# Two narrow projections in one tile, a decay computed a block earlier, first roundings among the gates, squares ahead of transfers

### What is the reference?

```
proj = rmsnorm(x) @ w_in      # split: hq hf hi hg | sz sxbc sdt(8) | gq gk gv gg glr(16) | lx lg | mg(4*1024)
ssd: dt = softplus(sdt + dt_bias)                        # sdt: 8 columns
gla: log_f = log_sigmoid(glr @ gla_gate_w + gla_gate_b) / 16   # glr: 16 columns; bcum = cumsum in chunks
branch_out = einsum('blnw,nwd->blnd', ys, w_branch)      # ys: the four branches' outputs
merged = sum_n sigmoid(mg)_n * branch_out_n
attention layer 2: q = rotate(norm(x @ w..)), k = rotate(norm(..)), attend
```

### What does the change do?

Five edits. (1) The 16 columns of glr are loaded beside the 8 of dt, and one projection of 48 rows makes both; ScalarE copies rows 32 to 48 out, stores them to memory and reads them back into A(11) during u = 3. Where glr's projection stood, at u = 4, one of the 32 gate projections is made instead. (2) The gate product of unit 5 (gz) moves ahead of the query projection of unit 5, in the second half of unit 4, and with it ScalarE's logarithm (decay_log) and VectorE's scans (decay_sums). (3) ScalarE's first eight roundings for the merge (branch_high) are put between the last gate stores, ahead of the reload of the residual. (4) The loads of the gates are queued one branch projection later, and VectorE waits for the last gate store from the second branch on. (5) In `raw`, the square that frees the PSUM tile is put ahead of the transfers that `rotated` issues.

The diff, without the declaration of two semaphores; "..." marks what is left out:

```diff
--- before.py
+++ after.py
@@ -447,7 +449,7 @@
                 xgemm(("sx", f), cols(win, SX + f * P))
-            xgemm(("dt",), cols(win, SDT, 8), m=8)
+            xgemm(("dt",), (cols(win, SDT, 32), cols(win, GLR, 16)), m=48)
             for f in range(3):
@@ -550,17 +552,21 @@
+            def gz(u):
+                gemm(("gz", u), a["gla_gate_w"][0][:, (u - 4) * P:(u - 3) * P], rhs=lambda k: A(11), kp=16, nk=1)
+
             for u in range(6):
...
                 if u == 4:
-                    xgemm(("glr",), cols(win, GLR, 16), m=16)
+                    mg()
                     spread(("onb", 3, 0), A(22))
...
                     w = u - 4
-                    pe.wait_ge(freed[bank(("glr",))], turn(("glr",)))
-                    gemm(("gz", u), a["gla_gate_w"][0][:, w * P:w * P + P], rhs=lambda k: A(11), kp=16, nk=1)
+                    if u == 4:
+                        pe.wait_ge(s_low_in, 16)
+                        gz(4)
                     vc = [GV + (2 * w + hh) * P for hh in range(2)]
@@ -673,6 +679,7 @@
                     elif u == 4:
+                        gz(5)
                         gla_q(u + 1)
@@ -762,10 +769,12 @@
                 for i in range(KD):
-                    loads.append(("gate", 8 * b + i))
                     split_gemm(("br", b, i), cols(wbr[b], i * P, nk=4), 4,
...
                                branch if i == 0 else None)
+                    if b or i:
+                        loads.append(("gate", 8 * b + i - 1))
+            loads.append(("gate", 31))
@@ -1216,7 +1225,12 @@
                 dst = WR[:, w % 4]
-                if len(src.shape) == 2:
+                if isinstance(src, tuple):
+                    sp.dma_start(dst[:, :, 0:32], src[0]).then_inc(s_half_in, 16)
+                    sp.wait_ge(s_half_in, 16 * (dups[0] + 1))
+                    dups[0] += 1
+                    src, dst = src[1], dst[:, :, 32:48]
+                elif len(src.shape) == 2:
                     dst = dst[0:kp, 0, 0:m]
@@ -1376,9 +1390,11 @@
             act.wait_ge(filled[bank(("dt",))], turn(("dt",)))
-            act.activation(A(0)[0:8, :], PS[bank(("dt",))][0:8, :], ACT.Identity, bias=par("dtb", 0, 8))\
-                .then_inc(freed[bank(("dt",))], 1)
+            act.activation(A(0)[0:8, :], PS[bank(("dt",))][0:8, :], ACT.Identity, bias=par("dtb", 0, 8)).then_inc(s_act_step, 1)
+            act.wait_ge(s_act_step, tick(s_act_step))
+            act.activation(A(25)[32:48, :], PS[bank(("dt",))][32:48, :], ACT.Copy).then_inc(freed[bank(("dt",))], 1)
             act.wait_ge(freed[bank(("dt",))], turn(("dt",)))
+            act.dma_start(a["gates"][31][0:16, :], A(25)[32:48, :]).then_inc(s_low_out, 16)
             act.activation(A(1)[0:8, :], A(0)[0:8, :], ACT.Abs).then_inc(s_act_step, 1)
@@ -1512,13 +1528,7 @@
             seeds(("yn", 1), A(0))
-            for u in range(6):
-                nh = 1 if u < 4 else 2
-                if u == 4:
-                    act.wait_ge(filled[bank(("glr",))], turn(("glr",)))
-                    act.activation(A(11)[0:16, :], PS[bank(("glr",))][0:16, :], ACT.Copy)\
-                        .then_inc(freed[bank(("glr",))], 1)
-                    act.wait_ge(freed[bank(("glr",))], turn(("glr",)))
+            def decay_log(u):
                 if u >= 4:
@@ -1531,6 +1541,16 @@
                 act.wait_ge(s_lnr, tick(s_lnr))
+
+            for u in range(6):
+                nh = 1 if u < 4 else 2
+                if u == 3:
+                    act.wait_ge(s_low_out, 16)
+                    act.dma_start(A(11)[0:16, :], a["gates"][31][0:16, :]).then_inc(s_low_in, 16)
+                if u == 4:
+                    gate_store(10)
+                if u < 5:
+                    decay_log(u)
                 if 1 <= u < 4:
@@ -1573,6 +1593,8 @@
                     act.wait_ge(freed[bank(("o", u, hh))], turn(("o", u, hh)))
+                    if u == 4 and hh:
+                        decay_log(5)
                     if u < 4 or u == 4 and hh:
@@ -1610,17 +1632,24 @@
+            def branch_high(b, k):
+                act.activation(R(16 + 4 * (b % 2) + k), A(4 * b + k), ACT.Copy).then_inc(s_yhi, 1)
+                act.wait_ge(s_yhi, tick(s_yhi))
+
+            first = [(b, k) for b in range(2) for k in range(4)]
             while gates_at[0] < 32:
                 gate_store(27 + gates_at[0] % 2)
+                if first and gates_at[0] > 22:
+                    act.wait_ge(s_ys, 16)
+                    branch_high(*first.pop(0))
+            while first:
+                branch_high(*first.pop(0))
             reload()
-            for b in range(4):
+            for b in range(2, 4):
+                n = J[("br", b - 2, KD - 1)]
+                act.wait_ge(filled[n % 4], n // 4 + 1)
                 for k in range(4):
-                    act.wait_ge(s_ys, 16)
-                    if b >= 2:
-                        n = J[("br", b - 2, KD - 1)]
-                        act.wait_ge(filled[n % 4], n // 4 + 1)
-                    act.activation(R(16 + 4 * (b % 2) + k), A(4 * b + k), ACT.Copy).then_inc(s_yhi, 1)
-                    act.wait_ge(s_yhi, tick(s_yhi))
+                    branch_high(b, k)
             for i in range(KD):
@@ -1669,12 +1698,12 @@
                 act.wait_ge(s_act_step, tick(s_act_step))
+                act.activation(sq[0:m, :], t[0:m, :], ACT.Square)\
+                    .then_inc(freed[bank(name)], 1)
+                act.wait_ge(freed[bank(name)], turn(name))
                 if turned is not None:
...
                     rotated(tmp, dst, starts, half, landed)
-                act.activation(sq[0:m, :], t[0:m, :], ACT.Square)\
-                    .then_inc(freed[bank(name)], 1)
-                act.wait_ge(freed[bank(name)], turn(name))
@@ -2241,6 +2270,8 @@
             def ssd_differ(h):
+                if h == 0:
+                    v.wait_ge(s_low_out, 16)
                 v.wait_ge(filled[bank(("seg", h))], turn(("seg", h)))
@@ -2294,15 +2325,11 @@
             v.wait_ge(s_dve_step, tick(s_dve_step))
-            for u in range(6):
-                nh = 1 if u < 4 else 2
-                if u == 4:
-                    v.memset(A(12), 0.0).then_inc(s_dve_step, 1)
-                    v.wait_ge(s_dve_step, tick(s_dve_step))
+            def decay_sums(u):
                 v.wait_ge(s_lnr, u + 1)
...
                 v.wait_ge(s_dve_step, tick(s_dve_step))
-                if nh == 2:
+                if u >= 4:
                     TS(A(18), A(18), 1.0 / 16.0).then_inc(s_dve_step, 1)
@@ -2310,6 +2337,14 @@
                     v.wait_ge(s_dve_step, tick(s_dve_step))
+
+            for u in range(6):
+                nh = 1 if u < 4 else 2
+                if u == 4:
+                    v.memset(A(12), 0.0).then_inc(s_dve_step, 1)
+                    v.wait_ge(s_dve_step, tick(s_dve_step))
+                if u < 5:
+                    decay_sums(u)
@@ -2389,6 +2424,8 @@
                 for hh in range(nh):
+                    if u == 4 and hh:
+                        decay_sums(5)
                     newton(("on", u, hh), A(22))
@@ -2439,8 +2476,9 @@
             lower_branch(1)
-            v.wait_ge(gate_out[1], 16 * 16)
             for b in range(4):
+                if b == 1:
+                    v.wait_ge(gate_out[1], 16 * 16)
                 for i in range(KD):
```

More of the change, by code:

```diff
@@ L166, in build @@
         s_half_in = sem("half_in")
+        s_low_out = sem("low_out")
+        s_low_in = sem("low_in")
         s_kraw = sem("kraw")
```

### What did one profiled run look like?

The page is one execution under the profiler, slowest core; times in us unless marked ns, Lnnn a source line. Parts: engine busy times, 40 slices in busy tenths (PEclk is TensorE's granted clock), DMA queues, the critical chain, the costliest instruction groups (busy, mean ns, idle before and its releaser), DMA issues.

```text
span 4108.5 us, 51728 instructions
## 1 busy us (share of the span) xinstructions
PE 3800.1 (92%) x21728; PEld 2981.4 (73%) x21728; DVE 1831.6 (45%) x2276; ACT 1297.3 (32%) x1521; POOL 910.3 (22%) x560
## 2 busy tenths in 40 slices
PE   6999999989999999999999899999887999988888
PEld 5778887867777778888887676666675566766667
DVE  5364444633715631101104555555652556445562
ACT  3243332332411011001002333445522566434341
POOL 3212221222323433333332311100031001101001
PEclk8999999999999999999999999999998999999999
DMA  3111111111135421111113111100021001100011
GB/s 131 36 42 52 52 42 42 42 52 44 47 112 163 131 72 51 51 46 49 49 45 130 55 41 40 37 14 29 32 79 29 12 12 25 34 19 24 16 52 65
DMA packets 276747, 215.07 MB, mean 52 GB/s; under 512 B 16240, under 2 KB 254992, under 8 KB 276528
## 3 DMA queue, kind: packets, MB, share of 16 engines
q1 hardware_dynamic: 256656, 146.01, 12.6%
q10 hardware_dynamic: 19872, 65.94, 4.5%
HBM read 170.11 MB, written 37.75 MB: 51 GB/s over the span
## 4 chain that ended last, share of the span: by engine, by line
PE 78%; DVE 11%; ACT 6%; issue 3%; ACTq 1%; DMA 0%; SPq 0%; DVEq 0%; POOL 0%; POOLq 0%
PE ps L329 32%; PE ps L346 16%; PE ps L377 12%; DVE AR L2062 3%; PE ps L1068 2%; DVE SM L2742 2%; DVE AR L2070 2%; PE ps L591 2%; PE ps L311 2%; PE ps L1079 1%; PE ps L1059 1%; PE ps L288 1%; PE ps L1090 1%; PE ps L422 1%; PE ps L404 1%
## 5 line engine op out<-in xcount | busy, mean ns | idle before, releaser
L2868 POOL CAST WH<-WR 128x1024 fp32r<-128x1024 f32 (+2 forms) x270 | 277.1, 1026 | 3048.4 <-DMA WR<-in_w_in 849.6
L2870 POOL TENSOR_TENSOR WL<-WR,WH 128x1024 fp32r<-128x1024 f32 (+2 forms) x270 | 594.5, 2202 | 21.6
L329 PE MATMUL ps<-XH,WH 128*128 128x512 f32 (+1 forms) x1984 | 503.3, 396 | 16.3 <-DVE AR L2336 9.6
L329 PE MATMUL ps<-XH,WL 128*128 128x512 f32 (+1 forms) x1984 | 491.1, 390 | 0.0
L329 PE MATMUL ps<-XL,WH 128*128 128x512 f32 (+1 forms) x1984 | 490.0, 389 | 0.0
L329 PEld LDWEIGHTS ps<-XH,WH 128*128 128x128 f32 (+1 forms) x1984 | 367.0, 187 | 104.0 <-DVE AR L2336 10.0
L2062 DVE TENSOR_TENSOR AR<-AR 128x512 f32<-128x512 f32 (+2 forms) x345 | 393.6, 1141 | 88.1 <-ACT AR L1538 39.4
L329 PEld LDWEIGHTS ps<-XH,WL 128*128 128x128 f32 (+1 forms) x1984 | 369.0, 186 | 82.7
L329 PEld LDWEIGHTS ps<-XL,WH 128*128 128x128 f32 (+1 forms) x1984 | 368.0, 185 | 81.8
L346 PE MATMUL ps<-ARR,WH 128*128 128x512 f32 x1600 | 398.8, 391 | 16.4 <-ACT ARR L1622 8.6
L346 PEld LDWEIGHTS ps<-ARR,WH 128*128 128x128 f32 x1600 | 301.3, 188 | 82.8 <-issue 10.0
(11 more groups left out here) (241 smaller groups left out, 5147.3 us busy)
## 6 DMA issues: line engine op xcount, KB each, us to landing
WR<-in_w_in SPq DMA_DIRECT2D x78, 512.0 KB, 3.8
WR<-in_w_ffn_in SPq DMA_DIRECT2D x44, 512.0 KB, 3.8
spill<-H ACTq DMA_DIRECT2D x32, 512.0 KB, 2.7
gates<-AR ACTq DMA_DIRECT2D x32, 512.0 KB, 2.8
AR<-gates SPq DMA_DIRECT2D x32, 512.0 KB, 3.5
H<-spill ACTq DMA_DIRECT2D x32, 512.0 KB, 5.3
WR<-in_w_in_e SPq DMA_DIRECT2D x26, 512.0 KB, 3.8
WR<-in_w_in_o SPq DMA_DIRECT2D x23, 512.0 KB, 3.9
```

The lines of the kernel that those rows point to most:

```text
L329: mm = pe.matmul(pt[0:m, h * 512:h * 512 + 512], wp[:, slot, k, 0:m], xp[:, k, h * 512:h * 512 + 512], start=i == 0, stop=i == 3 * KD - 1)
L2868: pool.tensor_copy(hi, full).then_inc(s_whi, 1)
L2870: pool.tensor_tensor(lo, full, hi, ALU.subtract).then_inc(s_wsplit, 1)
```

### What were the times without the change?

| | |
|---|---|
| time, median of 3 (lowest to highest) | 4122.47 us (4120.41 to 4129.11) |
| profiled execution: time, span | 4110.4 us, 4108.5 us |
| TensorE (PE) busy; weight load (PEld) | 3800.1 us (92%); 2981.4 us |
| VectorE (DVE), ScalarE (ACT), GpSimd (POOL) busy | 1831.6, 1297.3, 910.3 us |
| chain that ended last | PE 78%, DVE 11%, ACT 6%, issue 3% |
| mean granted TensorE clock | 0.966 of full speed |

### What happened to the run time?

Change in run time: -1.1%.

The changed kernel takes 4074.16 us (median of 4 executions, 4070.22 to 4082.07), the kernel before 4121.44 us beside it (4118.41 to 4129.11): 47.3 us less, ratio 0.9885 (95% interval 0.9865 to 0.9905). The profiled executions differ less: spans 4108.5 and 4071.7 us, 36.8 us. Of TensorE's busy time 12.4 us went (3800.1 to 3787.7 us), so the other 24.4 us were standing still.

A forecast was written before the change was run, and what follows sets the result against it. The prediction took TensorE, busy for 92% of the span, to bound the kernel. Its terms, 11.1 + 7 + 9 + 4 - 1 = 30 us, taken from 4122.5 us, gave 4092 us, range 4078 to 4107 us.

The forecast's parts named there:

- The removed projection: At u = 4, glr's 48 matmuls go and a gate projection fills the place: the whole 11.1 us comes back.
- The decay ahead of unit 5: Before unit 5's first level: 8.4 us of decay moves under unit 4's matmuls, delaying unit 4's norm a little; 7 us gained.
- The start of the merge: At the merge's start: the 7.7 us wait for the first rounding goes almost whole, with part of the low clock; 9 us.
- The squares: Squares run ahead of the transfers: of TensorE's 10.2 and 8.6 us waits for them, 4 us counted as gained.
- The new copy and transfers: An extra copy and two small transfers, beside busy matmuls: a cost of 1 us.

The follow-up runs named there:

- a second timing: The changed kernel, unedited, profiled and timed again beside the kernel before: 4083.79 us (6 executions) against 4120.01 us, ratio 0.9910.

### Why was the prediction right in its mechanism and low in its gain?

The main cause of the measured gain: TensorE no longer makes 48 matmuls of a projection with 16 columns, and no longer stands still at the start of the merge (with the slow matmuls behind that) and ahead of unit 5. By the time between the same matmuls in eight traces this is 10.9 + 12.4 + 8.3 us, and the squares ahead of the transfers add 4.8 us in the second attention layer. With 0.8 us of new cost around dt and 0.9 us given back at the merge's end the sum is 34.7 us. The forecast was 30 us, the profiled executions differ by 36.8 us, a second timing by 36.2 us, and the first timing by 47.3 us. In the first pair of traces TensorE stood still for 24.4 us less: 8.4 us of that lie ahead of unit 5, 8.6 us at the start of the merge and 7.6 us in the second attention layer.

Point by point:

- The removed projection was forecast at 11.1 us, and that the gate projection in its place would be one fewer later. Right: the tail of gate projections fell from 122.0 to 111.1 us in every kernel with this edit, with the others or alone.
- The decay ahead of unit 5 was forecast at 7 us: 8.4 us of chain, less a delay of unit 4's norm. Right in its mechanism, and a little low: from 841 to 915 us four traces with the old order took 74.2, 73.0, 75.5 and 75.5 us, four with the new one 64.2, 68.2, 65.8 and 66.7 us, 8.3 us less on the mean. The wait of 9.6 us (7.4 us in one of the four) went whole, and a wait of 1.0 to 1.8 us for unit 4's norm came in. With the decay alone put back, the wait was 9.6 us again.
- The start of the merge was forecast at 9 us, 7.7 us of wait and 1.3 us of slow clock. This is the term that was mis-sized: it is worth 12.4 us (39.9 to 40.2 us in four traces with the old order, 27.7 us in four with the new). There were four waits, 8.1 to 8.6 us together, not one, and about 4 us of matmuls at a lower clock. From there to the output projection's end the four kernels with the new order took 0.9 us more on the mean (267.9 in place of 267.0 us), which is less than they differ among themselves (265.1 to 269.6 us). The clock in the kernel before was 0.82 on the mean over 26 us there; 18% of 26 us are 4.7 us, and the forecast counted only 1.3 us of it and gave no reason.
- The squares were forecast at 4 us of 19 us of waits, since ScalarE's next instructions stay behind the same transfers. Right in size: 4.8 us, the means of four second layers with either order being 1020.8 and 1016.0 us. TensorE's two largest groups of waits for the square fell from 18.8 to 5.1 us together, but its idle time in the whole layer only from 123.0 to 117.2 us on the mean, as other waits took the rest.
- The new copy and transfers were forecast at 1 us. The stretch around dt took 134.3 and 135.0 us without them and 134.7 to 136.0 us with them, 0.8 us more on the mean.
- The range was the other failure. With every term as measured the sum would have been 4122.5 - 34.7 = 4087.8 us, still inside it. The range was put around a sum of terms and left out how far executions of one kernel lie apart: 4100.5 to 4131.4 us for 50 of the kernel before, 4070.2 to 4092.4 us for ten of the changed one. That the first timing came out below the range was in part luck: the first four of these ten were quick ones (median 4074.2 us); the median of all ten is 4078.5 us and that of the other six 4083.8 us.

What stays open: all executions together give 4119.8 - 4078.5 = 41.3 us, the stretches 34.7 us. The difference goes with the granted clock. Over 46 executions of the kernel before the time falls by 3.2 us for each 0.001 of the mean granted clock (a straight line through them); the ten of the changed kernel had 0.9652 on the mean, those 46 had 0.9631, which is 6.7 us, and at the same clock the changed kernel is 32.4 us faster. Whether the change itself raises the mean clock or the ten executions were lucky is not shown: the clock of the kernel before alone goes from 0.959 to 0.968. Stretches in which no matmul was moved, such as 165 to 700 us, differ by up to 6.3 us from one execution to another (531.2 to 537.5 us).

### What carries over to other kernels?

Where one engine is busy nearly all the time, the worth of an edit is the removed work plus the whole wait plus what runs slowly behind the wait: here, at the start of the merge, 8.6 us of waiting cost 12.2 us. Work of another engine that needs only early data (roundings, decays, logarithms) belongs under the matmuls of the stage before, not at the head of its own. Two single profiles can mislead by 6 us in one stretch when executions scatter (110.1 and 116.2 us for the same 110 us of the same kernel); take the same stretch from several traces, and widen a range by the scatter of the medians.

### What was not expected of the hardware?

The same instructions after the same waits ran at either clock in different executions. The stretch of TensorE's products for unit 5's output and what follows, in the kernel before and in the second profile of the changed kernel (from and to, length, busy us and instructions of PE, PEld, DVE, ACT and POOL, granted clock, DMA share, GB/s):

```profile
981.00:1011.00 30.00, 30.00 (x159) 23.08 (x159) 3.38 (x5) 8.38 (x9) 10.20 (x6) 1.00 0.26 78
```

```profile
972.00:1002.00 30.00, 30.00 (x139) 22.53 (x139) 3.38 (x5) 7.69 (x9) 10.16 (x6) 0.83 0.23 74
```

TensorE is busy throughout in both, but at 1.00 and 0.83 of the clock, and 159 against 139 matmuls are done. In the changed kernel's second profile the fall comes amid back-to-back small products, 2.7 us after a wait of 1.21 us; the kernel before has the same wait of 1.21 us there and keeps the full clock. Start, duration, form and count in the changed kernel:

```profile
970.37 0.68 PE L672 MATMUL ps<-AR 128*128 128x128 f32 x4 [1.21 <-ACT AR L1435]
...
972.65 0.48 PE L674 MATMUL ps<-AR 64*128 64x128 f32 x2
973.06 0.69 PE L672 MATMUL ps<-AR 128*128 128x128 f32 x2
973.68 0.79 PE L674 MATMUL ps<-AR 64*128 64x128 f32 x2
...
978.75 3.78 PE L379 MATMUL ps<-XH,WH 128*128 128x512 f32 x8
982.32 2.53 PE L379 MATMUL ps<-XH,WL 128*128 128x512 f32 x8
984.69 1.98 PE L379 MATMUL ps<-XL,WH 128*128 128x512 f32 x8
```

Two products take 0.48 us at 2.4 GHz and 0.79 us at 1.2 GHz, eight wide ones 1.98 and 3.78 us. It makes the stretch from 915 to 1,020 us 104.8 us in five traces and 109.3 to 109.4 us in three, whatever the edit. Such places are part of why executions of one kernel lie up to 31 us apart: the quickest of the kernel before, 4100.5 us, had a mean clock of 0.968, the longest, 4131.4 us, one of 0.959. The Trainium skill ("TensorE: Matmul & The Clock Gate", Part 1) states that the array's clock is at half by default and after idleness, and that the point at which it rises varies from run to run of the same kernel. The traces here agree that it varies, with 1.00 and 0.83 in the same stretch; the fall shown here came amid busy work, 2.7 us after a wait of 1.21 us.
